# Output products of two attentions as three split products each

## The edit

The out products become split ones. Weight chunks 20 and 21 are split three chunks ahead, in the last beats of the attentions; chunk 22 and 23 are split between the quarters of the heads' outputs, which are split into `x_hi` and `x_lo` after the last gate chunk and the last pair. The mixed input uses the same two buffers later, and so waits until the out products have read them. (`s in BEAT` holds with chunks 17, 18 and 19 at steps 13, 14 and 16.)

```diff
@@ -182,10 +182,10 @@
 
 
 
-RUNS = [("qkv", 20), ("mix", 4), ("peer_q", 2), ("conv_in_lat", 12), ("conv_out_split", 2), ("up_lat", 33), ("mla_q", 3), ("kv_first", 2), ("kv_last", 1), ("up_1", 33)]
+RUNS = [("qkv", 24), ("mix", 4), ("peer_q", 2), ("conv_in_lat", 12), ("conv_out_split", 2), ("up_lat", 33), ("mla_q", 3), ("kv_first", 2), ("kv_last", 1), ("up_1", 33)]
 LOGGED = ["mixnorm1_ctx", "ffnnorm_lat", "mixnorm1_lat", "ffnnorm1"]
 NORM_RUNS = ["qkv", "peer_q", "conv_in_lat", "up_lat", "up_1"]
-RUN_OF = {"qkv": ("qkv", 0), "gates": ("qkv", 12), "mix": ("mix", 0), "peer_q": ("peer_q", 0), "conv_in_lat": ("conv_in_lat", 0), "conv_out_split": ("conv_out_split", 0), "up_lat": ("up_lat", 0), "down_lat": ("up_lat", 22),
+RUN_OF = {"qkv": ("qkv", 0), "gates": ("qkv", 12), "out_moba": ("qkv", 20), "out_sb": ("qkv", 22), "mix": ("mix", 0), "peer_q": ("peer_q", 0), "conv_in_lat": ("conv_in_lat", 0), "conv_out_split": ("conv_out_split", 0), "up_lat": ("up_lat", 0), "down_lat": ("up_lat", 22),
           "mla_q": ("mla_q", 0), "kv_first": ("kv_first", 0), "kv_last": ("kv_last", 0), "up_1": ("up_1", 0), "down_1": ("up_1", 22)}
 
 SPLIT_BEFORE = {}
@@ -527,6 +527,8 @@
         s_prob_s = sem("probs_ready_by_scalar")
         s_gated = sem("gates_ready")
         s_mixed = sem("mixed_ready")
+        s_heads_hi = sem("high_heads_ready")
+        s_heads_lo = sem("split_heads_ready")
         s_mix_hi = sem("high_mixed_ready")
         s_mix_lo = sem("split_mixed_ready")
         s_shift = sem("peer_shifted_ready")
@@ -1223,19 +1225,21 @@
 
             wait_emptied(pe, "pair", HALVES // 2 - 1)
             for n, stage in enumerate(("out_moba", "out_sb")):
+                pe.wait_ge(s_heads_lo, 2 * n + 2)
                 for s in range(2):
-                    wt = ring[slot_of(stage, s)].rearrange("p (k n) -> p k n", k=4)
-                    wait_weights(pe, stage, s)
+                    _, _, slot, count = split_of(stage, s)
+                    pe.wait_ge(w_split[slot], count)
                     for g in range(2 * s, 2 * s + 2):
                         wait_free(pe, stage, g)
                         for m in range(2):
                             col = (g % 2) * 256 + m * P
                             for k in range(4):
-                                mm = nc.tensor.matmul(bank[bank_of(stage, g)][:, m * T:(m + 1) * T],
-                                                      wt[:, k, col:col + P], o_t[:, 4 * n + k, :],
-                                                      start=(k == 0), stop=(k == 3))
+                                first, mm = three(
+                                    bank[bank_of(stage, g)][:, m * T:(m + 1) * T], x_hi[:, 4 * n + k, :], x_lo[:, 4 * n + k, :],
+                                    slot, lambda a: a.rearrange("p (k n) -> p k n", k=4)[:, k, col:col + P],
+                                    k == 0, k == 3)
                                 if g == 2 * s and m == k == 0:
-                                    opens(stage, s, mm)
+                                    opens(stage, s, first)
                         mm.then_inc(full[bank_of(stage, g)], 1)
             mods(40)
             pe.wait_ge(s_context, 16)
@@ -1807,6 +1811,13 @@
                 layer, m = quad // (MOD_QUADS // 2), 8 * (quad % (MOD_QUADS // 2))
                 leave("mod_turn", quad, mod[:, layer, m:m + 8, :], cols=slice(0, 16))
 
+            def high_ahead(c):
+
+                if c + 3 < 20:
+                    high("qkv", c + 3)
+                elif c + 3 < 22:
+                    high("out_moba", c + 3 - 20)
+
             def leave_chunk(c):
 
                 stage, s = chunk_name(c)
@@ -1854,14 +1865,22 @@
                     leave("pair", (s - 4) // 2, o_t[:, (s - 4) // 2, :], cols=slice(0, T))
                 if 2 <= s < HALVES + 2:
                     leave("turn", s - 2, prob_t[(s - 2) % 2], cols=slice(0, PACK))
-                if s in BEAT and BEAT[s] + 3 < 20:
-                    high("qkv", BEAT[s] + 3)
+                if s in BEAT:
+                    high_ahead(BEAT[s])
 
             wait_all_emptied(act, "gates", 8)
+            for g in range(4):
+                wait_emptied(act, "pair", 2 * g + 1)
+                here = slice(2 * g, 2 * g + 2)
+                nc.scalar.activation(x_hi[:, here, :], o_t[:, here, :], ACT.Copy).then_inc(s_heads_hi, 1)
+                if g < 2:
+                    high("out_sb", g)
             for n in range(2):
                 here = gate[:, 8 * n:8 * n + 8, :]
                 nc.scalar.activation(here, here, ACT.Sigmoid).then_inc(s_gated, 1)
             for n in range(4):
+                if n == 2:
+                    wait_full(act, "out_sb", 3)
                 if n < 3:
                     high("mix", n)
                 for g in ((), (0, 1), (2, 3), ())[n]:
@@ -2380,10 +2399,23 @@
                     back(s - 1)
                 if s in BEAT and BEAT[s] + 3 < 20:
                     low("qkv", BEAT[s] + 3)
-
+                elif s in BEAT and BEAT[s] + 3 < 22:
+                    low("out_moba", BEAT[s] + 3 - 20)
+
+
+            for g in range(4):
+                v.wait_ge(s_heads_hi, g + 1)
+                here = slice(2 * g, 2 * g + 2)
+                tt(x_lo[:, here, :], o_t[:, here, :], x_hi[:, here, :].bitcast(F32), ALU.subtract).then_inc(s_heads_lo, 1)
+                if g < 2:
+                    low("out_sb", g)
 
             def low_mixed(g):
 
+                if g == 0:
+                    wait_full(v, "out_moba", 3)
+                if g == 2:
+                    wait_full(v, "out_sb", 3)
                 v.wait_ge(s_mix_hi, g + 1)
                 v.wait_ge(s_mixed, g + 1)
                 here = slice(2 * g, 2 * g + 2)

```

## The computation

```python
xn = rmsnorm(h, norm1_g[l])
proj = xn @ w_in[l]
q_a, k_a, v_a, q_b, k_b, v_b, gate_a, gate_b = jnp.split(proj, split_at, axis=-1)
y_a = _merge(moba_attention(...)) @ w_out_moba[l]          # [256, 512] @ [512, 1024]
y_b = _merge(stick_breaking_attention(...)) @ w_out_sb[l]  # [256, 512] @ [512, 1024]
mixed = jax.nn.sigmoid(gate_a) * y_a + jax.nn.sigmoid(gate_b) * y_b
h = h + mixed @ w_mix_out[l]
h = h + peer_ffn(rmsnorm(h, norm2_g[l]), peer_w_q[l], ...)
```

## Baseline

| What | Value |
|---|---|
| Median time | 1836.08 us |
| Profiled execution, its own span | 1835.2 us |
| TensorE matmuls busy | 1700.3 us, 93% of the span |
| VectorE, ScalarE, GpSimd busy | 1138.6, 583.8, 576.1 us |
| ScalarE, high copy of one weight chunk (L1755) | mean 1914 ns |
| VectorE, low copy of one weight chunk (L2169) | mean 2291 ns |
| ScalarE, high copy of a quarter of the mixed input (L1870), on its timeline | 0.63 us |
| VectorE, low copy of such a quarter (L2169), on its timeline | 0.69 us |
| PE in the chain that ended last | 57% (DMA 21%, VectorE 10%) |

### Its profile

How to read it: one execution, slowest core, us unless ns; L and a number is a source line. 1 busy time by engine, 2 the same in 40 slices (tenths; PEclk the granted TensorE clock), 3 DMA queues, 4 the chain that set the end, 5 groups by cost and what they waited for, 6 DMA issues and landing times.

```text
span 1835.2 us, 24781 instructions
## 1 busy us (share of the span) xinstructions
PE 1700.3 (93%) x9778; PEld 1328.9 (72%) x9778; DVE 1138.6 (62%) x2089; ACT 583.8 (32%) x924; POOL 576.1 (31%) x570
## 2 busy tenths in 40 slices
PE   7999999998879889799878987999999999999999
PEld 6876689775635456566546665989999865679997
DVE  4344447887688786767778667485553436635553
ACT  4443434221221122121211113444333545634332
POOL 0111100766667666557767671000000010000000
PEclk9998999999999989899989999999999999999999
DMA  7998877999999999999999996845555323035553
GB/s 268 317 325 276 308 252 231 390 409 409 409 407 392 409 385 409 395 356 408 408 409 409 409 405 217 278 151 184 184 185 169 110 68 105 1 115 184 184 187 133
DMA packets 223420, 515.93 MB, mean 281 GB/s; under 512 B 13324, under 2 KB 122204, under 8 KB 223324
## 3 DMA queue, kind: packets, MB, share of 16 engines
q0 software_dynamic: 86784, 318.80, 45.0%
q1 hardware_dynamic: 136192, 195.71, 31.3%
q10 hardware_dynamic: 348, 0.11, 0.0%
HBM read 513.53 MB, written 1.05 MB: 280 GB/s over the span
## 4 chain that ended last, share of the span: by engine, by line
PE 57%; DMA 21%; DVE 10%; POOL 6%; issue 3%; ACT 2%; SPq 0%; DVEq 0%; POOLq 0%; ACTq 0%
PE bank L949 10%; DMA more<-in_peer_v_dram,idx 9%; PE bank L952 9%; PE bank L950 9%; DMA more<-in_peer_u_dram,idx 9%; POOL more L841 6%; PE wide L1369 5%; PE bank L1317 4%; DVE more L2577 3%; PE wide L1098 2%; PE bank L1600 1%; PE bank L1289 1%; PE wide L1646 1%; DMA weights<-in_w_in_dram 1%; PE bank L1024 1%
## 5 line engine op out<-in xcount | busy, mean ns | idle before, releaser
L2169 DVE TENSOR_TENSOR low_weights<-weights,high_weights 128x2048 fp32r<-128x2048 f32 x107 | 244.9, 2291 | 312.5 <-ACT high_weights L1755 311.9
L2577 DVE CUSTOM_DVE_ANT_0 more<-more,wide 128x1024 f32<-128x1024 f32 x256 | 310.7, 1218 | 154.5 <-DMA more<-in_peer_u_dram,idx 148.7
L949 PE MATMUL bank<-high_input,high_weights 128*128 128x256 f32 x1264 | 360.8, 285 | 7.8 <-DVE low_input L2169 6.7
L950 PE MATMUL bank<-high_input,low_weights 128*128 128x256 f32 x1296 | 364.1, 281 | 0.0
L952 PE MATMUL bank<-low_input,high_weights 128*128 128x256 f32 x1264 | 357.5, 283 | 0.0
L841 POOL DMA_INDIRECT more<-in_peer_u_dram,idx x256 | 276.2, 1079 | 196.9 <-DVE dots L2577 86.7
L1369 PE MATMUL wide<-more,rstd 128*128 128x512 f32 x476 | 238.9, 640 | 68.8 <-ACT rstd L1944 51.7
L1755 ACT ACTIVATE high_weights<-weights 128x2048 fp32r<-128x2048 f32 x107 | 204.6, 1914 | 304.1 <-DMA weights<-in_ffn_w_gate_dram 79.2
L841 POOL DMA_INDIRECT more<-in_peer_v_dram,idx x256 | 254.2, 993 | 120.5 <-issue 70.3
L949 PEld LDWEIGHTS bank<-high_input,high_weights 128*128 128x128 f32 x1264 | 239.6, 190 | 17.2 <-issue 17.1
L950 PEld LDWEIGHTS bank<-high_input,low_weights 128*128 128x128 f32 x1296 | 248.6, 192 | 0.5 <-issue 0.5
(11 more groups left out here) (310 smaller groups left out, 2414.5 us busy)
## 6 DMA issues: line engine op xcount, KB each, us to landing
weights<-in_ffn_w_down_dram SPq DMA_DIRECT2D x33, 1024.0 KB, 4.9
weights<-in_ffn_w_gate_dram SPq DMA_DIRECT2D x30, 1024.0 KB, 5.4
weights<-in_ffn_w_up_dram SPq DMA_DIRECT2D x30, 1024.0 KB, 5.5
weights<-in_conv_w_in_dram SPq DMA_DIRECT2D x24, 1024.0 KB, 9.2
weights<-in_w_in_dram SPq DMA_DIRECT2D x20, 1024.0 KB, 9.7
nrm<-in_mod_w_dram POOLq DMA_DIRECT2D x14, 1024.0 KB, 8.0
sq<-in_mod_w_dram POOLq DMA_DIRECT2D x13, 1024.0 KB, 6.8
h_ctx<-in_mod_w_dram POOLq DMA_DIRECT2D x13, 1024.0 KB, 7.1
```

The source lines that it names most:

```text
L949: first = nc.tensor.matmul(out, cut(high), hi, start=start, stop=False, **more_args)
L950: nc.tensor.matmul(out, cut(w_lo[b]), hi, start=False, stop=False, **more_args)
L2169: return nc.vector.tensor_tensor(out, a, b, op)
L2577: nc.vector.tensor_tensor_reduce(u, u, wide[0][:, :], 1.0, 0.0, ALU.mult, ALU.add, dots[:, n % 16:n % 16 + 1]).then_inc(s_dot, 1)
```

## Expected

The prediction took TensorE as the bound around the change and summed 2 + 5.5 + 5.5 - 4.9 + 2 to about 10 us slower, predicting 1845.5 us, range 1839 to 1850.

## Timing with the edit

About level: a run takes 0.34% more time than it did.

The change made the kernel slower: 1841.91 us median of 19 runs (1834.46 to 1848.23), against 1835.25 us (19 runs, 1827.38 to 1838.34) for the kernel before. The ratio is 1.0034, with a 95% interval of 1.0024 to 1.0045, or 6.2 us.

What follows compares the result with a forecast made beforehand.

Steps and rivals of the forecast that it cites:

- ScalarE waits for chunk 21 and so holds up TensorE: Attention step 14: ScalarE waits for chunk 21 to land and copies it, costing about 2 us at chunk 19's opening.
- Idle TensorE ahead of the out products: After the last pair: quarters of the heads and weight copies precede the first product, about 5.5 us of idle TensorE.
- Another 5 to 6 us before the second half: After `out_moba`: late chunk 23 delays quarters and sigmoids, so TensorE waits 5 to 6 us for `out_sb` banks.
- Cheaper products: Out products: 192 rounded records 0.12 us apart replace 128 float32 ones, taking about 23 us and saving some 4.9 us.
- Later copies for the mix product: Behind `out_sb`: splits of mix chunk 2 and the mixed input's last quarters come later, adding 1 to 3 us.

## Afterwards

### Why the prediction was right, and where it was not

The measured cause of the slowdown is that TensorE waits longer than before at two places, behind weight copies that ScalarE and VectorE make in program order, and that it runs at half rate for a while after each of these waits. The last attention steps lose 3.05 us (2.00 us of waiting, the rest at the lower clock), and ahead of the out products stand 5.30 us more of waiting. The cheaper products return only 2.55 us. With the splits moved into stretches where both engines stood idle, and the last out weight chunk (chunk 23) loaded earlier, the same products made the kernel 0.23% faster than before (ratio 0.9977, 0.9962 to 0.9993).

The prediction said slower, 1845.5 us in a range of 1839 to 1850; measured were 1841.91 us. (Its terms add up to 10.1 us, which on 1836.08 would be 1846.2 us; it gives no reason for the 0.7 us between.) Its terms:

- **ScalarE waits for chunk 21 and so holds up TensorE: 2 us forecast, 3.05 measured.** The place was right, and so was the wait: TensorE waited 2.81 us and not 0.81 for ScalarE's copy of the modulation row, which ended at 214.26 us, behind the high copy of chunk 21. What the forecast lacked is the lower clock behind the wait: eight matmuls took 1.90 us instead of 1.06, and with those that follow this makes the other 1.04 us. The way there had a second part. Chunk 21 had landed when ScalarE came to it, since ScalarE was late itself: it had waited 3.48 us for chunk 20 in step 13, and VectorE's low copy of that chunk stood ahead of the next softmax. In a kernel that differs by constant matmuls put into the idle stretch ahead of the out products, the wait for chunk 20 happened to be only 2.43 us; there ScalarE did wait for chunk 21, 0.77 us, and TensorE 2.64 us. That the copies of these two chunks are the cause was shown by making them in step 16: chunk 19 opened 24.84 us after chunk 17 again (24.85 before, 27.90 with the change). How the loss divides between the two no run shows.
- **Idle TensorE ahead of the out products: 5.5 us forecast, 5.3 measured.** ScalarE and VectorE took a quarter of the heads, a weight chunk and the next quarter in turn, as forecast. With all quarters ahead of the weights, the wait fell from 5.78 to 2.39 us. Trainium skill, "TensorE: Matmul & The Clock Gate", section "Architectural detail: the array is 16× 32×32, not 1× 128×128": ScalarE and VectorE take their instructions strictly in order. The trace agrees; both hold the ready quarter back behind 1.90 and 2.29 us of weight copy.
- **Another 5 to 6 us before the second half (the `out_sb` products): the step that failed.** No gap stood there in the changed kernel. Counted from the opening of chunk 17, the forecast had a bank free at 61.0 us and TensorE done with the first half at 55.5. In the trace the first bank is free at about 58.5 us and the second half opens at 58.69. The bank came free earlier since chunk 23 landed in 6.1 us; the forecast times fit a load of 10.7 us, which is what chunks 20 and 21 had taken. TensorE came later since it had started 0.8 us later and at half rate. The wait itself is real and was only hidden: with the gap filled by constant matmuls it showed as 2.80 us, with the quarters ahead of the weights (chunk 23 landing in 10.0 us) as 4.89, and with all splits moved (9.1 us) as 2.93.
- **Cheaper products: 4.9 us saved forecast, 2.55 measured.** The price of 0.12 us per matmul was right, but the first 25 or so started 0.21 us apart, since the clock had fallen to 0.50 in the idle gap. Filling the gap kept it at 1.00, and with chunk 23 loaded earlier as well the products took 22.88 us. The forecast had no term for the clock. Trainium skill, "TensorE: Matmul & The Clock Gate", section "What's actually happening": the gate lowers the clock to 1.2 GHz when TensorE has been idle and gives 2.4 GHz back after sustained work. The trace agrees, with 0.50 at 236 to 241 us and 0.12 us spacing from 242.
- **Later copies for the mix product: 1 to 3 us forecast, -0.84 measured.** The mix product opened 4.88 us behind the out products, 5.72 before. The mixed input's last quarter was ready in time all the same.
- **Not forecast: 1.46 us at the first peer query product.** It took 7.42 us (302.65 to 310.07) instead of 5.98, as the clock fell again, behind a wait of 1.43 us that is the same in both kernels. This one is only seen, not shown to be an effect of the change.

So the measured time lies in the range in part by luck: errors of opposite sign cancelled. The forecast was 8.5 us too high by the wait that did not show (5.5), the mix term (2.8) and the idle stretch (0.2), and 4.9 us too low in the three places where the clock fell (1.05, 2.35 and 1.46); 10.1 - 8.5 + 4.9 gives the 6.4 us between the two profiles.

### What to carry to other kernels

A product that TensorE computes faster is worth its gain only if its operands are ready: before moving to split products, find the idle stretches of the engines that split, and put each copy there rather than three chunks ahead by rote. Look at what releases the transfers too; a load that the new product itself releases comes late once the product is fast or early, and removing only the first wait may merely show the second one. Count a TensorE gap of some microseconds as more than its length, as the matmuls behind it may start at half rate: here a gap of 5.78 us cost 2.3 us more, and one of 2.93 us cost 2.75 us more.

### What the runs showed of the hardware that was not expected

The clock did not go by the length of the last wait alone. Ahead of the out products' halves, waits of 5.78 us (the change), 4.89 (quarters ahead of the weights) and 2.93 (all splits moved) were followed by matmuls 0.21 us apart, and waits of 2.80 (gap filled) and 2.39 us (quarters ahead of the weights, first half) were not. In step 15, among the small modulation products, waits of 2.64 to 3.52 us for ScalarE's row copy were followed by half rate each time (four kernels), and a wait of 0.81 us never (four kernels). Ahead of the first peer query product the wait is 1.43 or 1.44 us in all eight kernels. Four of them ran it at full rate, in 5.97 to 5.99 us: the kernel before, the one with the quarters ahead of the weights, and both with all splits moved. The other four ran it partly at half rate, in 7.4 us: the change, the one with chunks 20 and 21 split in step 16, and both with the gap filled. Trainium skill, "TensorE: Matmul & The Clock Gate", section "What's actually happening": the monitor behind the gate runs on its own beat, not aligned with the kernel, so that the point of the transition varies. That would account for such a split, but with one profile for each kernel no run here shows it.

Loads of the same size took very different times. Chunk 23, 1 MB, landed 12.1 us after its issue before the change, 6.1 with it, 10.0 with the quarters ahead of the weights, and 5.1 when it was issued earlier (all splits moved). The context load of 1 MB landed in 14.3 us before the change, and in 4.8 us with chunk 23 loaded earlier and all splits moved. No run shows what sets these times.
